# S5 recurrence: drive and read matrices made by VectorE, kept sizes by ScalarE, skip matmuls of 32 columns

**Profile.** How to read it: one execution, slowest core, us unless ns; L and a number is a source line. 1 busy time by engine, 2 the same in 40 slices (tenths; PEclk the granted TensorE clock), 3 DMA queues, 4 the chain that set the end, 5 groups by cost and what they waited for, 6 DMA issues and landing times. The chain is left out here.

```text
span 4197.7 us, 39799 instructions
## 1 busy us (share of the span) xinstructions
PE 3280.6 (78%) x14176; PEld 2263.2 (54%) x14176; DVE 2394.5 (57%) x3172; ACT 1210.2 (29%) x1887; POOL 1012.9 (24%) x787
## 2 busy tenths in 40 slices
PE   5899995557999828777777777759996686965598
PEld 1687773436888713333333333238874475854487
DVE  1754225657975576565565565454436356587374
ACT  1422112334533411111111111024433233445552
POOL 0000004002000047545545455310002004245210
PEclk8899996778999969999999999989997597987699
DMA  9664220007953469999999999945540043500053
GB/s 364 261 249 176 85 98 31 6 7 276 380 188 136 160 265 427 427 427 427 428 427 427 427 428 427 427 190 193 193 148 11 11 159 123 185 33 1 16 199 126
DMA packets 177606, 941.77 MB, mean 224 GB/s; under 512 B 22072, under 2 KB 27576, under 8 KB 99160
## 3 DMA queue, kind: packets, MB, share of 16 engines
q0 software_dynamic: 82944, 604.02, 34.6%
q1 hardware_dynamic: 94560, 336.53, 22.6%
HBM read 938.37 MB, written 2.10 MB: 224 GB/s over the span
## 5 line engine op out<-in xcount | busy, mean ns | idle before, releaser
L1454 PE MATMUL bank<-pe_v_rows,pe_diag 128*128 128x512 f32 x1920 | 910.5, 624 | 335.4 <-DMA pe_v_rows<-in_expert_v,pe_staged_v 195.3
L1317 DVE SCALAR_TENSOR_TENSOR pe_junk<-pe_u_rows,h_rows 128x2048 f32<-128x2048 f32 x256 | 587.0, 2293 | 442.5 <-DMA pe_u_rows<-in_expert_u,pe_staged_u 431.6
L1454 PEld LDWEIGHTS bank<-pe_v_rows,pe_diag 128*128 128x128 f32 x1920 | 364.1, 197 | 881.2 <-issue 566.2
L1262 POOL DMA_INDIRECT pe_u_rows<-in_expert_u,pe_staged_u x256 | 338.8, 1323 | 227.1 <-DVE pe_junk L1317 133.2
L1262 POOL DMA_INDIRECT pe_v_rows<-in_expert_v,pe_staged_v x248 | 309.1, 1246 | 341.1 <-PE bank L1454 288.3
L1415 ACT ACTIVATE pe_diag<-ident,pe_weights 128x128 f32<-128x128 f32 x240 | 91.5, 399 | 733.1 <-PE bank L1454 732.8
L347 DVE TENSOR_TENSOR in_rest<-in_ring,in_top 128x1024 fp32r<-128x1024 f32 x112 | 136.8, 1224 | 284.6 <-ACT in_top L316 284.6
L246 PE MATMUL bank<-h_parts,b_top 128*128 128x512 f32 x768 | 271.0, 397 | 9.1 <-DVE b_rest L347 9.0
L347 DVE TENSOR_TENSOR c_rest<-c_ring,c_top 128x1024 fp32r<-128x1024 f32 x128 | 168.9, 1322 | 126.8 <-ACT c_top L316 126.6
L316 ACT ACTIVATE in_top<-in_ring 128x1024 fp32r<-128x1024 f32 x112 | 118.7, 1060 | 385.8 <-PE bank L276 194.8
L347 DVE TENSOR_TENSOR ab_rest<-ab_ring,ab_top 128x1024 fp32r<-128x1024 f32 x112 | 137.1, 1225 | 157.4 <-ACT ab_top L316 157.4
(11 more groups left out here) (519 smaller groups left out, 6576.1 us busy)
## 6 DMA issues: line engine op xcount, KB each, us to landing
b_ring<-in_w_mix SPq DMA_DIRECT2D x128, 512.0 KB, 6.3
in_ring<-in_w_in SPq DMA_DIRECT2D x112, 512.0 KB, 3.8
ab_ring<-in_w_ab SPq DMA_DIRECT2D x112, 512.0 KB, 4.4
mod_ring<-in_w_mod SPq DMA_DIRECT2D x32, 1024.0 KB, 7.9
v_rows<-in_w_mod POOLq DMA_DIRECT2D x32, 1024.0 KB, 5.6
k_cols<-in_w_mod POOLq DMA_DIRECT2D x32, 1024.0 KB, 8.2
c_ring<-in_w_c_in SPq DMA_DIRECT2D x64, 512.0 KB, 4.0
c_ring<-in_w_glu_out SPq DMA_DIRECT2D x64, 512.0 KB, 4.2
```

Source lines behind the costliest of these rows:

```text
L1262: gp.indirect_dma_start(buf[:, slot, :], None, table, bass.IndirectOffsetOnAxis(ap=staged[which][:, tile, e:e + 1], axis=0)).then_inc(sems ...
L1317: nc.vector.scalar_tensor_tensor(out=junk[:, :], in0=ub[:, s, :], scalar=1.0, in1=h2tm[:, tile, :], op0=ALU.mult, op1=ALU.mult, accum_out= ...
L1454: mm = nc.tensor.matmul(banks[4 * tile + b][:, :], diag[:, e % 4, :], vb[:, s, b * 512:(b + 1) * 512], start=False, stop=False, skip_group ...
```

**Starting point.**

| what | value |
|---|---|
| time, median of 3 runs | 4202.14 us (4198.52 to 4207.25) |
| the profiled execution's own time, and its span | 4199.69 us, span 4197.7 us |
| recurrence in the span | 3698 to 3977 us, 279 us |
| PE busy in these 279 us | 164.60 us, mean granted clock 0.74 |
| DVE, ACT, POOL busy there | 193.74, 151.13, 119.24 us |
| DMA share there | 0.02 |
| L2195, skip matmuls, all four blocks | 128 passes, 25.7 us busy |
| L2086 and L2088 on POOL there, read matrices | 48 operations, 114.9 us busy |
| L2337 on DVE, 128x1024, beside POOL's work and without it | 2.23 and 1.23 us |
| outputs of the first block end; scan of the second (ten operations, without POOL 18.7 us) | 3795.1 us; 3785.0 to 3808.3 us |
| L2309, kept sizes on DVE | 4 operations, 6.4 us |

**Task.**

```python
def s5_ssm(u, lam_re, lam_im, log_step, b_re, b_im, c_re, c_im, d):
    # x_t = Lbar x_{t-1} + Bbar u_t ; y_t = Re(C x_t) + D u_t
    ...
    bu_re = jnp.einsum('gpc,blgc->blgp', bb_re, uf)
    bu_im = jnp.einsum('gpc,blgc->blgp', bb_im, uf)
    ...
    _, _, x_re, x_im = lax.associative_scan(_complex_combine, (a_re, a_im, bu_re, bu_im), axis=1)
    y = (jnp.einsum('gcp,blgp->blgc', c_re.astype(f32), x_re)
         - jnp.einsum('gcp,blgp->blgc', c_im.astype(f32), x_im))
    return y.reshape(Bsz, L, E) + d.astype(f32) * uf.reshape(Bsz, L, E)
```

**Change tried.** GpSimd only clears a read buffer. VectorE makes the drive matrices with the helper that GpSimd used (in two halves, into `s5_b1` and `s5_b2`), and then the read matrices, ahead of the scan of the block before. The kept sizes are written by ScalarE at the head of `take_x`, and VectorE waits for them ahead of the scan proper. The skip matmul moves 32 columns of `eye` instead of 128 and adds to 32 columns of its output. The diff, cut to its core:

```diff
@@ -2075,27 +2075,27 @@
         self.b1, self.b2 = sb("s5_b1", [P, QP // 2, STEP + 1, self.C]), sb("s5_b2", [P, QP // 2, STEP + 1, self.C])
         self.own_group = [(slice(64 * k, 64 * k + 64), slice(self.C * k, self.C * k + self.C)) for k in range(2)]
 
-    def product(self, link, q, steps, table, rows, out, op):
-        nc, C = self.nc, self.C
+    def product(self, eng, link, q, steps, table, rows, out, op):
+        C = self.C
         p1, p2 = self.b1[:, :, 0:steps, :], self.b2[:, :, 0:steps, :]
         for n0 in range(0, QP, QP // 2):
             here, pairs = slice(n0, n0 + QP // 2), slice(q * QP + n0, q * QP + n0 + QP // 2)
             for p, (k, n) in zip((p1, p2), rows):
                 row = self.raw[q % 2][:, here, k, :].unsqueeze(2).broadcast_to([P, QP // 2, steps, C])
                 by = table[:, n, :, pairs].rearrange("p s q -> p q s").unsqueeze(3).broadcast_to([P, QP // 2, steps, C])
-                link(nc.gpsimd.tensor_tensor(p, row, by, ALU.mult))
+                link(eng.tensor_tensor(p, row, by, ALU.mult))
             for part, cols in self.own_group:
-                link(nc.gpsimd.tensor_tensor(out[part, here, :, cols], p1[part], p2[part], op))
-
-    def drive(self, link, q):
+                link(eng.tensor_tensor(out[part, here, :, cols], p1[part], p2[part], op))
+
+    def drive(self, eng, link, q):
         table = self.tables[0]
-        self.product(link, q, STEP, table, ((0, 0), (1, 1)), self.gt[:, :, 0], ALU.subtract)
-        self.product(link, q, STEP, table, ((0, 1), (1, 0)), self.gt[:, :, 1], ALU.add)
-
-    def read(self, link, q):
+        self.product(eng, link, q, STEP, table, ((0, 0), (1, 1)), self.gt[:, :, 0], ALU.subtract)
+        self.product(eng, link, q, STEP, table, ((0, 1), (1, 0)), self.gt[:, :, 1], ALU.add)
+
+    def read(self, eng, link, q):
         table = self.tables[1]
-        self.product(link, q, STEP + 1, table, ((2, 0), (3, 1)), self.h[q % 2][:, :, 0], ALU.subtract)
-        self.product(link, q, STEP + 1, table, ((2, 2), (3, 3)), self.h[q % 2][:, :, 1], ALU.add)
+        self.product(eng, link, q, STEP + 1, table, ((2, 0), (3, 1)), self.h[q % 2][:, :, 0], ALU.subtract)
+        self.product(eng, link, q, STEP + 1, table, ((2, 2), (3, 3)), self.h[q % 2][:, :, 1], ALU.add)
 
 
 def s5_blocks(st, nc, t, banks, u, tables, rows, con):
@@ -2119,7 +2119,7 @@
         x, drives, walked = (sb(n, [P, 2, QP, GROUPS]) for n in ("x", "drives", "walked"))
         turn_by, kept = sb("turn_by", [P, 2, QP, GROUPS]), sb("kept", [P, QP, GROUPS])
         raw_in = [sem("ss_raw_in0"), sem("ss_raw_in1")]
-        d_in, zeroed, chain, gchain = sem("ss_d_in"), sem("ss_zeroed"), sem("ss_chain"), sem("ss_gchain")
+        d_in, zeroed, chain, kept_done = sem("ss_d_in"), sem("ss_zeroed"), sem("ss_chain"), sem("ss_kept")
         gt_done, turned, g_out = sem("ss_gt_done"), sem("ss_turned"), sem("ss_g_out")
         h_done, within, m_out, own_done, cleared = sem("ss_h_done"), sem("ss_within"), sem("ss_m_out"), sem("ss_own_done"), sem("ss_cleared")
         stacked, driven, x_in = sem("ss_stacked"), sem("ss_driven"), sem("ss_x_in")
@@ -2146,16 +2146,7 @@
 
         @block.gpsimd
         def _(gp):
-            link = Chain(gp, gchain)
             nc.gpsimd.memset(rows.h[1][:, :, :, :, :], 0.0).then_inc(cleared, 1)
-            for q in range(1, NQ):
-                gp.wait_ge(raw_in[q % 2], 16 * ((q + 1) // 2))
-                if q == 1:
-                    gp.wait_ge(cleared, 1)
-                else:
-                    gp.wait_ge(y_done, 2 * (q - 1))
-                rows.read(link, q)
-                gp.sem_inc(h_done, 1)
 
         @block.tensor
         def _(pe):
@@ -2192,7 +2183,7 @@
                         out = banks[2 + q % 2][32 * r:32 * r + 32, c * P:(c + 1) * P]
                         for s in range(2):
                             nc.tensor.matmul(out, now[:, 4 * c + r, s, :], rows.h[q % 2][:, 4 * c + r, s, 0:STEP, :].rearrange("p s c -> p (s c)"), start=(s == 0), stop=False)
-                        mm = nc.tensor.matmul(out, diag[32 * r:32 * r + 32, q % 2, c, :], eye[32 * r:32 * r + 32, :], start=False, stop=True)
+                        mm = nc.tensor.matmul(out[:, 0:32], diag[32 * r:32 * r + 32, q % 2, c, :], eye[32 * r:32 * r + 32, 0:32], start=False, stop=True)
                 mm.then_inc(within, 1)
 
             def outputs(q):
@@ -2247,6 +2238,9 @@
             def take_x(q):
                 if q >= 1:
                     act.wait_ge(scanned, q)
+                else:
+                    act.wait_ge(zeroed, 3)
+                nc.scalar.activation(kept[:, :, 1:], decay[:, pairs(q)].unsqueeze(2).broadcast_to([P, QP, GROUPS - 1]), ACT.Copy).then_inc(kept_done, 1)
                 for n in range(4):
                     act.wait_ge(driven, 4 * q + n + 1)
                     src = banks[4 + n % 2][:, :].rearrange("p (q s g) -> p s q g", q=4, s=2)
@@ -2289,7 +2283,7 @@
             nc.vector.memset(now[:, :, :, :], 0.0).then_inc(zeroed, 1)
             nc.vector.memset(m[:, :, :], 0.0).then_inc(zeroed, 1)
             link(nc.vector.memset(x[:, :, :, 0:1], 0.0))
-            link(nc.vector.memset(kept[:, :, 0:1], 0.0))
+            nc.vector.memset(kept[:, :, 0:1], 0.0).then_inc(zeroed, 1)
             dve.wait_ge(d_in, 32)
 
             def skip(q):
@@ -2306,7 +2300,6 @@
                     link(nc.vector.tensor_tensor(grid(turn_by[:, part]), far[0], near[part], ALU.mult))
                     link(nc.vector.tensor_tensor(grid(walked[:, part]), far[1], near[1 - part], ALU.mult))
                     link(nc.vector.tensor_tensor(turn_by[:, part], turn_by[:, part], walked[:, part], op))
-                link(nc.vector.tensor_copy(kept[:, :, 1:], decay[:, pairs(q)].unsqueeze(2).broadcast_to([P, QP, GROUPS - 1])))
 
             def scan(q):
                 by = [turn_by[:, k:k + 1].broadcast_to([P, 2, QP, GROUPS]) for k in range(2)]
@@ -2316,6 +2309,7 @@
                 link(nc.vector.tensor_tensor(drives[:, :, :, :], drives[:, :, :, :], by[0], ALU.mult))
                 link(nc.vector.tensor_tensor(drives[:, 0], drives[:, 0], walked[:, 0], ALU.add))
                 link(nc.vector.tensor_tensor(drives[:, 1], drives[:, 1], walked[:, 1], ALU.subtract))
+                dve.wait_ge(kept_done, q + 1)
                 for k in range(2):
                     link(nc.vector.tensor_tensor_scan(whole(walked[:, k]), whole(kept[:, :, :]), whole(drives[:, k]), 0.0, ALU.mult, ALU.add))
                 late, early = slice(1, GROUPS), slice(0, GROUPS - 1)
@@ -2330,15 +2324,16 @@
             def drive_rows(q):
                 dve.wait_ge(raw_in[q % 2], 16 * ((q + 1) // 2))
                 dve.wait_ge(turned, 8 * q)
-                p1, p2 = (walked[:, k].rearrange("p q (s c) -> p q s c", s=STEP) for k in range(2))
-                row = lambda k: rows.raw[q % 2][:, :, k, :].unsqueeze(2).broadcast_to([P, QP, STEP, rows.C])
-                by = lambda k: drive[:, k, :, pairs(q)].rearrange("p s q -> p q s").unsqueeze(3).broadcast_to([P, QP, STEP, rows.C])
-                for part, (a, b, op) in enumerate(((0, 1, ALU.subtract), (1, 0, ALU.add))):
-                    link(nc.vector.tensor_tensor(p1, row(0), by(a), ALU.mult))
-                    link(nc.vector.tensor_tensor(p2, row(1), by(b), ALU.mult))
-                    for own_rows, cols in rows.own_group:
-                        link(nc.vector.tensor_tensor(gt[own_rows, :, part, :, cols], p1[own_rows], p2[own_rows], op))
+                rows.drive(nc.vector, link, q)
                 dve.sem_inc(gt_done, 1)
+
+            def read_rows(q):
+                if q == 1:
+                    dve.wait_ge(cleared, 1)
+                else:
+                    dve.wait_ge(y_done, 2 * (q - 1))
+                rows.read(nc.vector, link, q)
+                dve.sem_inc(h_done, 1)
 
             skip(0)
             skip(1)
@@ -2346,6 +2341,7 @@
             for q in range(NQ):
                 if q + 1 < NQ:
                     drive_rows(q + 1)
+                    read_rows(q + 1)
                 scan(q)
                 if q + 2 < NQ:
                     skip(q + 2)
@@ -2392,8 +2388,8 @@
         link(self.nc.gpsimd.memset(self.rows.gt[:, :, :, :, :], 0.0))
         link(self.nc.gpsimd.memset(self.rows.h[0][:, :, :, :, :], 0.0))
         gp.wait_ge(self.raw_in, 16)
-        self.rows.drive(link, 0)
-        self.rows.read(link, 0)
+        self.rows.drive(self.nc.gpsimd, link, 0)
+        self.rows.read(self.nc.gpsimd, link, 0)
 
 
 class GluChain(SplitFirst):
```

**After the run.** Change in run time: -0.28%.

The changed kernel took 4191.89 us (median of 20 runs, 4184.43 to 4199.18) beside 4204.06 us of the kernel before (20 runs, 4195.52 to 4210.24). The ratio is 0.9972, with a 95% interval of 0.9965 to 0.9980: by the ratio 11.8 us faster, between 8.4 and 14.7 us.

The account below looks back on a forecast made before the run. The prediction took a loop between ScalarE and TensorE to bound the recurrence, with the kernel matmuls on the path four times. Moved work counted as off the path, and the skip matmul saved 8 us, giving 4194 us, range 4187 to 4202.

Parts of the forecast that it names:

- ScalarE and TensorE bind each other in a loop: Recurrence, four blocks: TensorE makes the kernels while ScalarE stands 15.49 us between its second and third state copies.
- the pair of passes of a skip matmul: TensorE's kernels: 32 columns for 128 shrink 0.34 us to 0.2, 0.13 saved, 16 times a block, four blocks, 8 us.
- Its bound of about 10 us: Skip slot on TensorE: the gain even if all the slot's streaming went; 3 us if mostly weight switch and fill.
- read matrices on VectorE take about 13 us: VectorE, before the third scan: 16 added half-size operations a block, about 0.8 us each, so about 13 us.
- the scan then still comes 8 us before ScalarE asks for it: VectorE's third scan: read matrices and scan end near 3827 us, ScalarE asks near 3835 us, so off the path.
- the kept sizes fit in a gap of ScalarE: ScalarE, each block: kept sizes cost about 1.1 us, within the 1.2 us it waits for the first state matmuls.
- what remains is the skip matmul: Recurrence: with read matrices and kept sizes off the path, only the skip matmul's shorter move gains, 8 us.
- it took it as neutral: Move of drive and read to VectorE: off the path, and VectorE's slowdown beside GpSimd, up to twice as long, goes.

Follow-up runs that it names:

- the second (ratio 0.9976): The whole change, unedited, timed once more beside the kernel before with only the skip matmuls at 32 columns: 4194.39 us, ratio 0.9976 (0.9967 to 0.9985).

**Why the prediction was right, and where it was wrong.**

The prediction forecast 4194 us, in a range of 4187 to 4202, and the changed kernel took 4191.89 us. The main cause of the gain is the skip matmul, a diagonal product that TensorE makes in each of the sixteen places of a block's kernels: with 32 columns moved for 128, a place takes 0.728 us and not 0.885, which is 0.157 us, sixteen times in each of four blocks, 10.0 us; the recurrence shrank from 264.8 to 254.7 us. With the matrices and kept sizes moved and the columns left at 128 the ratio was 1.0007 (0.9997 to 1.0018), with 64 columns a place took 0.78 us. But the columns alone did not keep all of that gain in the measured times; with the read matrices taken off GpSimd as well they did.

Point by point:

- It said that ScalarE and TensorE bind each other in a loop and that the kernel matmuls lie on it in all four blocks. Right: ScalarE's wait for them fell by 2.5 us in each block (13.62 to 11.10 in the first, 15.49 to 12.97 in the others), and the time fell with it.
- It said that the pair of passes of a skip matmul would shrink from 0.34 to 0.2 us, took that as 0.13 us, and so came to 8 us; 0.34 less 0.2 is 0.14, which would have made 9 us. The mechanism was right and the size too small: the pair shrank to 0.18 us, which with the place measured over a whole block is 10.0 us. This is the term that was mis-sized. Its bound of about 10 us, even if all the streaming of the slot went, was too low as well: three quarters of the columns gave that much, and at the same price for each column all of them would give an estimated 13 us.
- It said that read matrices on VectorE take about 13 us and that the scan then still comes 8 us before ScalarE asks for it. Right for the block that it looked at: 13.7 us, and 7.8 us of room. In the block before there was 0.2 us of room, which it had not looked at; in a second profile of the changed kernel ScalarE waited 0.32 us for that scan. Inside the recurrence that did no harm (253.5 us in that profile), since a later scan only takes the place of a wait that ScalarE has anyway: with the read matrices made twice ScalarE waited 13.72 us for the scan, and the recurrence grew by 0.8 us, though the measured time rose by 6 to 9 us.
- It said that the kept sizes fit in a gap of ScalarE. Right: 1.04 us, and the state copy behind them starts without a wait.
- It said that, with all this off the path, what remains is the skip matmul. For the whole change that came out, 10.0 of the recurrence's 10.1 us. What it left out is why the move is needed: it took it as neutral, because VectorE had room, and never looked at how much room GpSimd had. In the kernel before GpSimd ended the read matrices of the third block 3.4 us before TensorE took them. With the shorter kernels alone GpSimd's work started earlier against VectorE's scan, and took 43.0 and 44.1 us in two profiles for 39.8: in one execution it ended 0.15 us before it was wanted and cost nothing, in the other TensorE waited 1.28 us for it and then ran six places at the lower clock, 4.2 us lost in that block. The columns alone came out at ratios of 1.0000 (0.9983 to 1.0017) and 0.9991 (0.9977 to 1.0005), with executions up to 4228.65 us. With half of GpSimd's read work left out beside the columns the ratio was 0.9980 (0.9971 to 0.9989) and no execution was above 4198.52 us. So the move is worth nothing alone, and what the runs show fits that it protects the gain of the columns. That the forecast number held although this was not looked at is luck: both parts came together in one change.

What stays open: the slowest execution of the columns alone lies 26 us above its median, and the loss that a profile caught is 4.2 us. The slowest were not profiled. In one of the two profiles of the columns alone the recurrence lost nothing, and the ratio with half of GpSimd's work (0.9971 to 0.9989) overlaps the second of the columns alone (0.9977 to 1.0005). So GpSimd is shown as the cause of one loss in one execution, and as that of the whole difference in time it is not shown. Nor is it shown that the difference between 11.8 us by the first timing, 10.1 us by the second (ratio 0.9976) and 10.1 us by the traces is more than the spread of the other stages.

VectorE's and GpSimd's operations stood in each other's way. In the kernel before, with the other engine idle, VectorE's last addition of the scan took 1.21 us and GpSimd's pair of products 2.74 us; beside the other engine's work (not in the same moment) they took up to 2.43 and 6.05 us. The Trainium skill, SBUF — State Buffer, section "Who interferes with whom", has VectorE and GpSimd share one port pair under an exclusive lock; an addition that grew by 1.22 us, about one of GpSimd's products (2.74 us for two), agrees with that.

**What to carry to other kernels.**

When only some columns of the operand that a matmul moves are not zero, move only those and add to that part of the output; here each column of a pass cost 0.82 ns (0.157 us over two passes of 96 columns), even where the pass was short. Before you shorten a path, measure the slack of every engine that feeds it, the idle-looking helper as well: the 3.4 us that GpSimd had was enough before, and with the shorter kernels one profile had 0.15 us left and the other none. A part of a change that measures as nothing alone may still be what lets another part pay, so time the parts alone and together.

**What the runs showed of the hardware.**

In one execution with the short skip matmuls and the read matrices on GpSimd, a wait of 1.28 us on TensorE was followed by 7.2 us at a granted clock of 0.53; both together cost 4.2 us.

Where TensorE goes from the read products (tiles of 128 rows) to the skip products (tiles of 32 rows) and back, the weight load stood about 0.20 us each time in the kernel before. After the change the stop ahead of the skip loads was still there, 12.7 us over 64 places, while that ahead of the read products' loads fell from 12.2 us to 2.8 us. The Trainium skill, TensorEngine Tiling (Array Packing), section "Key Properties", says that a change of tiling mode drains TensorE; the stop ahead of the skip loads agrees, at 0.20 us a switch. It does not single out the drain as the cause: the weight loads of the outputs stood 14.1 us in the same trace, with tiles of one size.

After the change VectorE did the read matrices of the third block in 13.7 us with GpSimd idle; before it GpSimd needed 39.8 us for them, most of the time beside VectorE's work.
